# Turning attention probabilities with block transposes and SBUF-to-SBUF transfers

### What does this kernel compute?

```python
def gqa_attend(q, k, v):
    s = jnp.einsum('bqhgd,bkhd->bhgqk', q, k).astype(jnp.float32) * (GQA_HEAD_DIM ** -0.5)
    p = jax.nn.softmax(s, axis=-1).astype(v.dtype)
    return jnp.einsum('bhgqk,bkhd->bqhgd', p, v)

    ...
    k_all = jnp.concatenate([kc, k], axis=1)
    v_all = jnp.concatenate([vc, v], axis=1)
    o = sweep_query_blocks(lambda qb: gqa_attend(qb, k_all, v_all), q).reshape(B, S, GQA_WIDTH)
    y = (o * jax.nn.silu(g)) @ p["w_out"]
```

### Which lines change?

The class that handles the pairs of this layer is replaced. Exponentials are written in four bands of columns; VectorE transposes all 32x32 blocks of a head's probabilities in place; and sixteen transfers from SBUF to SBUF put band r of partition band q where band q of partition band r belongs. A transfer has 32 partitions of 64 nk floats (2,560 bytes each in a long pair, 80 KB; 1.25 MB a pair). Three buffers of 2560 columns serve in a ring as source and destination. The transfers of a pair are issued by SyncE after those of the pair before have landed. The keys' columns are permuted so that chunk and position within it fit, bank 6 goes to the projections (which use 5 and 6 in the long pairs), and each long pair has five places for fill-in work as before, with the exponentials in places 0 and 1 and the block transposes in places 1 and 2.

```diff
--- before.py
+++ after.py
@@ -2405,6 +2405,82 @@
         self.t["pt_v"] = self.bank_free[bank] = self.pt_v.at
 
 
+class Moved:
+    def __init__(self, k, n_tiles, per_tile, chunks, bufs, mx, rsum):
+        self.k, self.bufs, self.mx, self.rsum = k, bufs, mx, rsum
+        self.pairs = [(n, p, chunks(n)) for n in range(n_tiles) for p in range(per_tile)]
+        self.scored, self.maxed, self.expd, self.flipped, self.weighed = k.flags(
+            "s_scored", "s_maxed", "s_exp", "s_flipped", "s_weighed")
+        self.moved = k.flags(*(f"s_moved{i}" for i in range(6)))
+        self.t = {}
+        self.first_free, self.free7 = FREE, FREE
+    def cols(self, g, b):
+        return slice(1280 * b, 1280 * b + self.pairs[g][2] * P)
+    def rows_buffer(self, g):
+        return self.bufs[2 * g % 3][:, 0:256 * self.pairs[g][2]]
+    def turned_buffer(self, g):
+        return self.bufs[(2 * g + 1) % 3][:, 0:256 * self.pairs[g][2]]
+    def of_head(self, g, b):
+        return self.rows_buffer(g).rearrange("p (q b x) -> p b q x", q=4, b=2)[:, b]
+    def dve_max(self, g):
+        dve, i = self.k.dve, 2 * self.pairs[g][1]
+        dve.wait_ge(*self.t["scored", g])
+        src = self.k.ps[:, 0:2560].rearrange("p (b t) -> p b t", b=2)[:, :, 0:self.pairs[g][2] * P]
+        dve.e.tensor_reduce(self.mx[:, i:i + 2], src, AX, ALU.min).then_inc(*self.maxed.up())
+        self.t["max", g, 0] = self.t["max", g, 1] = self.maxed.at
+    def act_exp(self, g, b):
+        act, i = self.k.act, 2 * self.pairs[g][1] + b
+        act.wait_ge(*self.t["max", g, b])
+        act.wait_ge(*(self.t["pv", g - 2] if g > 1 else self.first_free))
+        act.e.activation(self.of_head(g, b), self.k.ps[:, self.cols(g, b)].rearrange("p (q x) -> p q x", q=4), ACT.Exp, bias=self.mx[:, i:i + 1], scale=-1.0,
+                         accum_out=self.rsum[:, (2 * g + b) % 16:(2 * g + b) % 16 + 1]).then_inc(*self.expd.up())
+        self.t["exp", g, b] = self.expd.at
+    def dve_flip(self, g, b):
+        self.k.dve.wait_ge(*self.t["exp", g, b])
+        self.k.dve.e.transpose(self.of_head(g, b), self.of_head(g, b)).then_inc(*self.flipped.up())
+        self.t["flip", g] = self.flipped.at
+    def sp_move(self, g):
+        sp, moved, n = self.k.sp, self.moved[g % 6], 64 * self.pairs[g][2]
+        sp.wait_ge(*self.t["flip", g])
+        sp.wait_ge(*(self.t["moved", g - 1] if g else self.first_free))
+        src, dst = self.rows_buffer(g), self.turned_buffer(g)
+        for step in range(4):
+            for q in range(4):
+                r = (q + step) % 4
+                sp.e.dma_start(dst[32 * r:32 * r + 32, n * q:n * q + n], src[32 * q:32 * q + 32, n * r:n * r + n]).then_inc(*moved.up(16))
+        self.t["moved", g] = moved.at
+    def pe_weigh(self, g, values):
+        k, (n, p, nk) = self.k, self.pairs[g]
+        o = 128 * (p % 4)
+        turned = self.turned_buffer(g).rearrange("p (q b c t) -> p b c q t", q=4, b=2, c=nk)
+        k.pe.wait_ge(*self.free7)
+        k.pe.wait_ge(*self.t["moved", g])
+        for c in range(nk):
+            for b in range(2):
+                ins = k.pe.e.matmul(k.bank(7)[64 * b:64 * b + 64, o:o + 128], values(c, b), turned[:, b, c],
+                                    start=c == 0, stop=c == nk - 1, skip_group_check=True)
+        ins.then_inc(*self.weighed.up())
+        self.t["pv", g] = self.weighed.at
 class Keys:
 
 
@@ -2504,6 +2580,7 @@
     OT = keys.OT.rearrange("p (k t) -> p k t", k=8)
     qn, kn, rs, ss, mx, rsum, rin = keys.qn, keys.kn, keys.rs, keys.ss, keys.mx, keys.rsum, keys.rin
     q3, t3 = (x.rearrange("p (h d) -> p h d", h=16) for x in (qb, tmp))
+    kT_of = kT.rearrange("p a (q c t) -> p a q c t", q=4, c=NTT)
     srcs = keys.srcs
     x2v = dr["x2"].rearrange("(n p) d -> n p d", p=P)
     ctx1v = dr["ctx1"].rearrange("(n p) d -> n p d", p=P)
@@ -2696,7 +2773,7 @@
             t["k", i] = t["tmp"] = normed.at
         elif kind == "kturn":
             dve.wait_ge(*t["kturn"])
-            dve.e.tensor_copy(kT[:, :, P * i:P * i + P], k.bank(6)[:, 0:256].rearrange("p (a t) -> p a t", a=2)).then_inc(*evac_v.up())
+            dve.e.tensor_copy(kT_of[:, :, :, i, :], k.bank(6)[:, 0:256].rearrange("p (a q t) -> p a q t", a=2, q=4)).then_inc(*evac_v.up())
             t["kT"] = free[6] = evac_v.at
 
     def pool_keys(kind, i=None):
@@ -2761,7 +2838,7 @@
     dve.e.tensor_scalar(qn, qn, -0.125, None, ALU.mult).then_inc(*normed.up())
     t_qn = normed.at
 
-    st = Pairs(k, NTT, 8, lambda n: CTX if n < CTX else NTT, Pb, mx, rsum)
+    st = Moved(k, NTT, 8, lambda n: CTX if n < CTX else NTT, [Pb[0], k.f(O_PT, 2560), Pb[1]], mx, rsum)
     for h in range(2):
         t["OT", h] = FREE
 
@@ -2886,10 +2963,13 @@
 
     def places(g):
 
-        return max(st.parts(g), 2) if g >= 0 else 2
+        return 5 if g >= 0 and st.pairs[g][2] == NTT else 2
 
     def exp_at(g, b):
-        return 1 + b if places(g) > 2 else 0
+        return b if places(g) > 2 else 0
+    def flip_at(g, b):
+        return 1 + b if places(g) > 2 else 1
 
     def everything():
         G = len(st.pairs)
@@ -2916,8 +2996,6 @@
                     yield ("consume", st.pairs[g - 1][0], (g - 1) // 4 % 2, g - 1)
             if g < G:
                 for u in range(places(g)):
-                    if g >= 0 and u < st.parts(g):
-                        yield ("pturn", g, u, n + 1 == NTT and place >= len(todo))
                     if place < len(todo):
                         yield from todo[place]
                     place += 1
@@ -2927,6 +3005,11 @@
                         yield ("exp", g + 1, 1)
                         if p == 0:
                             yield ("silu", n)
+                    for b in range(2):
+                        if g + 1 < G and u == flip_at(g, b):
+                            yield ("flip", g + 1, b)
+                            if b:
+                                yield ("move", g + 1)
         yield ("attention_end", G - 1)
         first, second = ([("lat",) + x for x in m.order(i)] for i in range(2))
         products = out_slots(NTT - 1)
@@ -2941,11 +3024,11 @@
         for slot in products[9:]:
             yield from slot
 
-    turns_of_banks, two_banks, own = itertools.cycle((4, 5)), [True], {}
+    turns_of_banks, around, own = {False: itertools.cycle((4, 5)), True: itertools.cycle((5, 6))}, [False], {}
 
     def claim(*what):
 
-        own[what] = next(turns_of_banks) if two_banks[0] else 5
+        own[what] = next(turns_of_banks[around[0]])
         return own[what]
 
     def pe_product(kind, n, lhs, w, half, kk, ready):
@@ -2962,8 +3045,8 @@
 
         n, p, nk = st.pairs[g]
         aa, j = p // 4, p % 4
-        if nk != CTX and two_banks[0]:
-            two_banks[0] = False
+        if nk != CTX and not around[0]:
+            around[0] = True
             pe.wait_ge(*free[4])
         if g:
             pe.wait_ge(*st.t["exp", g - 1, 1])
@@ -2974,7 +3057,8 @@
             hs = slice(64 * b, 64 * b + 64)
             if x == 5:
                 pe.wait_ge(*shared.at)
-            ins = pe.e.matmul(k.ps[:, 1280 * b + lo:1280 * b + hi], qT[hs, aa, j, :], kT[hs, aa, lo:hi], start=True, stop=True, skip_group_check=True)
+            columns = kT_of[hs, aa, :, 0:CTX, :].rearrange("p q c t -> p q (c t)") if nk == CTX else kT[hs, aa, lo:hi]
+            ins = pe.e.matmul(k.ps[:, 1280 * b + lo:1280 * b + hi], qT[hs, aa, j, :], columns, start=True, stop=True, skip_group_check=True)
             if x == 2:
                 ins.then_inc(*shared.up())
         ins.then_inc(*st.scored.up())
@@ -2989,22 +3073,20 @@
                 m.feed.x_free, m.feed.h_free = feed.x_free, [t["mm"], t["qb"]]
             ahead[0](*x)
         elif kind == "attention_end":
-            two_banks[0] = True
+            around[0] = False
             for b in range(5):
                 free[b] = st.t["exp", x[0], 1]
-            free[6], free[7] = st.free6, st.free7
+            free[7] = st.free7
             m.feed.junk, m.feed.junk_free, m.feed.banks, m.feed.own_banks[2] = m.junk, st.weighed.at, (4, 5), (4, 3)
         elif kind == "keys_end":
             feed.hTs, feed.h_free = [hT], feed.h_free[0:1]
-            st.p_free = [product.at, product.at]
+            st.first_free = product.at
             t["keys_end"] = (normed.at, evac_v.at, evac_a.at, feed.out_v.at, feed.out_a.at, mod.gathered.at, mod.added.at)
         elif kind == "score":
             if x[0] == 0:
                 for tok in t["keys_end"]:
                     pe.wait_ge(*tok)
             pe_score(*x)
-        elif kind == "pturn":
-            st.pe_turn(*x)
         elif kind == "weigh":
             aa = st.pairs[x[0]][1] // 4
             st.pe_weigh(x[0], lambda c, b: V[:, c, 128 * aa + 64 * b:128 * aa + 64 * b + 64])
@@ -3049,8 +3131,6 @@
             ahead[1](*x)
         elif kind == "exp":
             st.act_exp(*x)
-        elif kind == "pturn" and x[1] < 2:
-            st.act_turn(*x)
         elif kind == "consume":
```

(6 more changed lines are left out.)

### What did one profiled run look like?

The page is one execution under the profiler, slowest core; times in us unless marked ns, Lnnn a source line. Parts: engine busy times, 40 slices in busy tenths (PEclk is TensorE's granted clock), DMA queues, the critical chain, the costliest instruction groups (busy, mean ns, idle before and its releaser), DMA issues.

```text
span 3465.3 us, 55903 instructions
## 1 busy us (share of the span) xinstructions
PE 3351.6 (97%) x23745; PEld 1960.7 (57%) x23745; DVE 1681.9 (49%) x2746; ACT 1104.9 (32%) x1863; POOL 502.6 (15%) x479
## 2 busy tenths in 40 slices
PE   9999999999999999999999999999999999999999
PEld 4566555655433333446565656556555777577764
DVE  3655666644311118335544555443226666566642
ACT  2333343311111115333333333333213444344420
POOL 0332222302100014111010010101102000200000
PEclk9999999999999999999999999999999999999999
DMA  3112211213999899400000000031200000000001
GB/s 119 32 62 74 68 39 56 88 56 118 363 339 388 313 355 393 105 19 12 8 19 19 19 19 1 13 120 37 75 7 13 1 1 15 25 1 1 1 28 70
DMA packets 115535, 302.66 MB, mean 87 GB/s; under 512 B 13158, under 2 KB 55590, under 8 KB 102102
## 3 DMA queue, kind: packets, MB, share of 16 engines
q1 hardware_dynamic: 78496, 231.83, 18.5%
q10 hardware_dynamic: 29878, 42.09, 3.4%
q0 software_dynamic: 6912, 25.17, 2.0%
HBM read 345.67 MB, written 55.10 MB: 116 GB/s over the span
## 4 chain that ended last, share of the span: by engine, by line
PE 86%; DVE 7%; ACT 3%; DMA 2%; issue 1%; POOL 0%; SPq 0%; ACTq 0%; DVEq 0%; POOLq 0%
PE ps L2956 12%; PE ps L467 9%; PE ps L2344 6%; PE ps L1876 6%; PE ps L2977 5%; PE ps L2315 4%; PE ps L3706 4%; PE ps L2389 4%; PE ps L4002 3%; PE ps L3360 3%; PE ps L1290 3%; PE ps L1896 3%; PE ps L3693 3%; PE ps L3638 2%; ACT sb L2289 2%; PE ps L2611 2%
## 5 line engine op out<-in xcount | busy, mean ns | idle before, releaser
L2956 PE MATMUL ps<-sb 128*128 128x512 f32 x960 | 460.6, 598 | 8.9 <-DVE sb L2217 4.9
L2289 ACT ACTIVATE sb<-ps,sb 128x1280 f32<-128x1280 f32 (+1 forms) x288 | 353.5, 1233 | 286.4 <-DVE sb L2373 284.7
L467 PE MATMUL ps<-sb 128*128 128x512 f32 x704 | 345.4, 610 | 0.6 <-ACT sb L669 0.6
L2344 PE MATMUL ps<-sb 128*64 128x128 f32 x5248 | 318.3, 275 | 2.7 <-DVE sb L2404 1.8
L2344 PEld LDWEIGHTS ps<-sb 128*64 128x64 f32 x5248 | 283.6, 137 | 50.6 <-issue 47.0
L2268 DVE TENSOR_REDUCE sb<-ps 128x2 f32<-128x2560 f32 (+1 forms) x80 | 191.8, 2398 | 160.7 <-PE ps L2977 160.7
L2110 POOL TENSOR_TENSOR sb<-sb 128x1 f32<-128x1 f32 (+3 forms) x114 | 132.2, 1160 | 873.5 <-DVE sb L2106 873.5
L2331 DVE COPY sb<-ps 128x512 f32<-128x512 f32 x192 | 132.0, 689 | 221.4 <-PE ps L2315 221.1
L2315 PEld LDWEIGHTS ps<-sb 128*128 128x128 f32 x1344 | 149.3, 141 | 154.0 <-issue 62.1
L1876 PE MATMUL ps<-sb 128*64 128x512 f32 x1024 | 228.4, 599 | 4.0 <-DMA sb<-in_exp_up 3.0
L2323 ACT ACTIVATE sb<-ps 128x512 f32<-128x512 f32 x144 | 85.6, 597 | 450.6 <-PE ps L2315 450.6
(11 more groups left out here) (389 smaller groups left out, 4851.8 us busy)
## 6 DMA issues: line engine op xcount, KB each, us to landing
sb<-in_exp_gate SPq DMA_DIRECT2D x65, 1024.0 KB
sb<-in_exp_up SPq DMA_DIRECT2D x65, 1024.0 KB
sb<-in_exp_down SPq DMA_DIRECT2D x65, 1024.0 KB
sb<-in_l_w_mod ACTq DMA_DIRECT2D x12, 2048.0 KB, 16.2
d_ys<-sb ACTq DMA_DIRECT2D x32, 512.0 KB, 4.2
d_ys<-sb SPq DMA_DIRECT2D x64, 256.0 KB
sb<-d_x SPq DMA_DIRECT2D x32, 512.0 KB, 4.0
sb<-in_w_in SPq DMA_DIRECT2D x22, 512.0 KB, 4.6
```

The costliest lines, as they stand in the source:

```text
L467: ins = pe.e.matmul(k.bank(6 + half), wt[i % 2][:, kk, :], xT[:, kk, half_of(half)], start=kk == 0, stop=kk == 7)
L2289: act.e.activation(self.Pb[g % 2][:, self.cols(g, b)], self.k.ps[:, self.cols(g, b)], ACT.Exp, bias=self.mx[:, i:i + 1], scale=-1.0, accum ...
L2344: ins = k.pe.e.matmul(k.bank(7)[64 * b:64 * b + 64, o:o + 128], values(c, b), self.PT[:, nk * b + c, :], start=c == 0, stop=c == nk - 1, s ...
L2956: ins = pe.e.matmul(k.bank(b), lhs[:, kk, :], w[:, kk, 512 * half:512 * half + 512], start=kk == 0, stop=kk == 7)
```

### What were the times without the change?

| | |
|---|---|
| measured time, median of 3 (range) | 3470.2 us (3468.4 to 3475.2) |
| span of the profiled execution | 3465.3 us |
| TensorE busy over the span | 97% |
| VectorE / ScalarE / GpSimd busy | 49% / 32% / 15% |
| grouped-query attention, first to last score matmul | about 1431 to 2366 us |
| 1850 to 2000 us (long pairs): PE / DVE / ACT busy of 150 us | 145.3 / 73.5 / 57.9 us |
| the same stretch: share of the 16 DMA engines, GB/s | 0.07, 22 GB/s |
| the same stretch: granted TensorE clock | 1.00 |
| 2300 to 2390 us (last tile): PE busy of 90 us, DMA share | 79.7 us, 0.29 |

### Did it help?

The kernel now needs 1.1% more time.

The kernel after takes 3508.3 us (median of 4 runs, 3504.1 to 3511.0) against 3469.3 us before: ratio 1.0108, 95% interval 1.0094 to 1.0122. That is 39 us or 1.1% slower, beyond the noise though small. The profiled execution spans 3509.7 us, against 3465.3 us.

The account below looks back on a forecast made before the run. TensorE was taken to set the attention's pace; 141 us from long pairs, 7 from short ones and perhaps 15 of waits, less 40 for stalls, gave about 123 us saved: 3347 us, range 3285 to 3440.

Parts of the forecast that it names:

- TensorE loses 2.2 us a long pair, and a few tenths of waiting: Long pairs: twenty transposes leave TensorE, 5 x 0.44 = 2.2 us a pair, plus a few tenths waiting on bank copies.
- VectorE has room for two block transposes of 1.5 to 2.2 us: Long pairs: two 128x1280 transposes raise VectorE from about 6.5 to 8 us, below a pair of 10.5 to 11 us.
- A set of transfers takes 8 to 10 us and hides behind a long pair: Transfer queue: 1.3 MB in sixteen pieces a pair, 8 to 10 us, hidden if a set takes less than a pair.
- The wait allowed to one product (almost two pairs): Attention: the product has almost two pairs of time to wait for its transfers, though sets run one after another.
- The sixteen short pairs gain 0.44 us each: The 16 two-chunk pairs: fewer TensorE transposes save 16 x 0.44 = 7 us.
- Forty us of stalls, from VectorE's order and from weight loads in the last tile: Deduction of 40 us: VectorE's fixed order behind exponentials, and large weight loads sharing the queue in the last eight pairs.
- The rival that was named: a near-fixed 1 us for each small transfer, 3650 us: Long pairs: sets take 16 us, each pair waits, 64 x 2.8 = 179 us lost; all slower outcomes together had 0.20.

### Why the prediction of 3347 us was wrong

The main cause: issuing a transfer occupies SyncE's queue for 0.59 us (median), the same for 16 and for 80 KB. Sixteen of them take 10.2 us, and with the landing that the next set waits for, sets of transfers follow each other every 11.75 us in the long pairs, whose other work takes 10.6 us, and every 11.2 us in the short ones, whose other work takes 6.7 us. This, and not TensorE, paces the attention of the new kernel. With the same bytes in four transfers a pair, the kernel took 3326.7 us against 3508.3; with sixteen transfers of a fifth of the bytes, 3482.4 us.

- **TensorE loses 2.2 us a long pair, and a few tenths of waiting.** Right: once the transfers were cut to four a pair, a long pair took 10.63 us against 13.24 before, 2.6 us less in all.
- **VectorE has room for two block transposes of 1.5 to 2.2 us.** Right, at the low end: 1.495 us each, and it kept up with pairs of 10.63 us.
- **A set of transfers takes 8 to 10 us and hides behind a long pair.** This step failed. It was priced by kilobytes, from transfers of 512 and 1152 KB that had landed in 4.0 and 9.3 us. The sixteenfold cost of issuing stood in none of those rows, as each was one instruction. A set takes 11.75 us, against 10.63 us of other work. The condition set for hiding, a set shorter than a pair, was the right one; the size of the set was not. The wait allowed to one product (almost two pairs) is of no use when a set takes longer than a pair: the sets pile up until each pair takes as long as a set. So a long pair gained 1.3 us and not 2.6.
- **The sixteen short pairs gain 0.44 us each.** This was the larger error, and of sign. Their work is 6.7 us a pair, but a set of 16 KB transfers costs nearly what one of 80 KB does. They rose to 11.1 us a pair: 69.6 us lost, which eats the 70.9 us that the long pairs gained. With four transfers a pair they took 105.2 us in all, less than the 107.3 before. The same condition had not been asked of the short ones. TensorE's mean granted clock there also went from 0.99 to 0.82 as its idle time grew, and was 0.96 with four transfers; whether the lower clock costs any of the 69.6 us is not shown.
- **Forty us of stalls, from VectorE's order and from weight loads in the last tile.** Too small, and right in part of its cause. The last tile lost 19 us where its eight long pairs were to gain 17.6, and the drain behind it (from the last pair's row maximum to the next layer's first projection) lost 15, where sets must land with little left to overlap: 52 us in all. Four transfers a pair brought back the 19 us and 10 of the 15, which is the cost of the sets. But even then the last tile took 98.5 us, hardly less than the 98.8 before. There the weight loads that were named do show: a set issued behind the next layer's weights took 18.6 to 22.5 us to land, against a median of 5.3 us in the long pairs, and TensorE waited 8.2 us for it. VectorE's order had no price that the runs show: with its two block transposes a pair unchanged, the long pairs took 10.63 us.
- **The rival that was named: a near-fixed 1 us for each small transfer, 3650 us.** Its mechanism is what happened. Its price was too high (0.64 us from issue to issue, and a set of 11.75 us where it had 16), it was put on the long pairs alone, which gained all the same, and it shared a chance of 0.20 with the other slower outcomes. That the time came out slower, as in that rival, came from the short pairs and the end of the attention, which it left out.

By the stretches of the two profiled executions, +4.7 us ahead of the attention, +69.6 in the short pairs, -70.9 in the long ones, +19.1 in the last tile, +15.3 in the drain and +6.5 behind it give the 44 us between the spans. The 6.5 us lie in code that the change leaves alone, and come from the clock. For 12 us there TensorE was granted 1.2 GHz in the kernel after, and 2.4 GHz in the same code of the kernel before (windows view, after and then before; the granted clock is the third number from the end):

```profile
3065.20:3077.20 12.00, 12.00 (x25) 5.56 (x24) 2.58 (x5) 3.34 (x5) 0.00 (x0) 0.50 0.01 3
...
3027.30:3039.30 12.00, 11.55 (x59) 6.84 (x61) 4.83 (x9) 4.54 (x7) 0.00 (x0) 1.00 0.01 2
```

The kernels with four transfers and with a fifth of the bytes show the same dip (0.50 for 12 us) and spend 1089.4 us in that code, as the kernel after does (1089.5); the one with sixteen transfers on two queues has no dip and spends 1082.8 us, as the kernel before does (1083.0). In the 6 us up to this stretch TensorE was busy 4.8 to 4.9 us in all five, so what decides whether the clock falls stays open.

The Trainium skill, "DMA: Bandwidth & Descriptors", section "Rules for kernel authors", says that spreading transfers over several issuing engines adds no bandwidth and only saves the sequencer's issue time. The runs agree as far as they go, and show what this saving can be worth: eight transfers on SyncE and eight on ScalarE took 3413.0 us, 95 us less than all on SyncE. The Trainium skill, "SBUF — State Buffer", section "The DMA setup-cost knee", puts the setup of a transfer at some 50 ns and a few hundred ns more; the 590 ns that the trace shows on the issuing queue are at the upper end of that.

Two things were not tried. One is four transfers that do the right exchange of bands: the band of columns would have to change with the band of partitions inside one transfer. 3326.7 us is thus what the rest of the design allows, not a time of a finished kernel. The other is a set that does not wait for the landing of the set before. The diff shows why it waits: with three buffers, a set writes into the buffer that the set before reads. Sixteen issues alone take 10.2 us, less than the 10.63 us of a long pair, so in the long pairs it is this wait on top of the issues that makes the set too long; in the short pairs, with 6.7 us of work, the issues alone are too long. What a fourth buffer would bring is not shown.

### What carries over to other kernels?

Price a group of transfers three ways: bytes, the landing of the last one, and the number of issues times the issue's duration on its queue, here 0.6 us each. Where a set waits for the set before, its landing adds to its issues. Compare the largest with the shortest period of the loop it has to hide behind, for each size of iteration by itself, since here an issue cost as much for 16 KB as for 80 KB. Here SyncE's queue (SPq) held 21% of the chain of waits while the transfer engines were 12 to 50% busy: the sign of too many transfers, not of too many bytes.

### What did the runs show of the hardware?

- A transfer between bands of 32 partitions in SBUF: 0.59 us on SyncE's queue at 16 KB and at 80 KB, 0.89 us at 320 KB (medians); it lands in 1.8, 2.1 and 5.3 us.
- The same transfer issued by ScalarE holds ScalarE: eight took 5.3 to 6.7 us of its queue in the two sets looked at.
- A block transpose of 128x1280 takes 1.495 us on VectorE, in place and with columns in four bands, and 128x256 in one plain transpose 0.447 us.
- TensorE's granted clock in the short pairs followed how busy it was kept: 0.99 at 114 of 120 us busy, 0.96 at 113, 0.89 at 94, 0.82 at 77.
- The clock can also fall in code that is the same and as busy as before: in three of five kernels TensorE was granted 1.2 GHz for 12 us of the same code, and in two it was not; the fall cost 6.5 us.
- A set of 320 KB transfers issued behind the next layer's weight loads landed after 18.6 to 22.5 us, where the median in the long pairs was 5.3 us.
